# Feed-forward of a hybrid attention layer: inverse root moved behind the up products, row sums by a matrix of ones, first splits moved into attention

## What was changed

Three things are changed. (1) Half of the mixed rows (four of eight tiles, the gated linear attention's) and the first output weight unit are split by VectorE during attention, into buffers of their own; the other four tiles are split one by one, and the first product waits for each as it comes to it. (2) h is x1 times the factor alone; the shift enters as two more columns of the products' moving operand (288 becomes 290), one per segment of tokens. The inverse root multiplies the outputs of the up products, and the two extra columns come in as biases of the silu and of the gate. (3) The sums of squares are formed by a 128x128 matrix of ones, so that each partition holds the sum of every token; GpSimd takes the power -0.5 of the whole 128x288 tile, with no diagonal and no spreading matmul. In the final norm, ScalarE and GpSimd form three of eight output tiles, and the output DMAs alternate between two queues.

```diff
@@ ring
+    if u == LATE_UNITS[0]:
+        return g.first_out[part is g.w_lo][:, :]
@@ attention, VectorE
+                def ahead_of_output(j):
+                    rows, (hi, lo), u = g.mixT[:, 0:GH, :], (a[:, 0:GH, :] for a in g.mix_parts), LATE_UNITS[0]
+                    if j == 1:
+                        dve.tensor_copy(hi, rows).then_inc(s.mix_hi0, 1)
+                    if j == 2:
+                        dve.wait_ge(s.mix_hi0, 1)
+                        dve.tensor_tensor(lo, rows, hi.bitcast(F32), ALU.subtract)
+                    if j == 3:
+                        unit_arrived(dve, g, u)
+                        dve.tensor_copy(ring_at(g, u, g.w_hi), staged(g, u)).then_inc(s.w_hi, 1)
+                    if j == 4:
+                        ring_low(dve, g, u)
@@ feed-forward, ScalarE
-                act.activation(mix_hi[:, :, :], g.mixT[:, :, :], ACT.Copy).then_inc(s.mix_hi, 1)
+                for k in range(GH, KC):
+                    act.activation(mix_hi[:, k, :], g.mixT[:, k, :], ACT.Copy).then_inc(s.mix_hi, 1)
+                def scaled(ct):
+                    act.wait_ge(s.x1, ct + 1)
+                    for c, r0, r1 in SEGMENTS:
+                        last = act.activation(h[:, ct, r0:r1], x1[:, ct, r0:r1], ACT.Copy, scale=factor_of(g, 1, c, ct))
+                    last.then_inc(s.h2, 1)
+                    act.wait_ge(s.h2, ct + 1)
+                    act.activation(h_hi[:, ct, 0:ROWS], h[:, ct, :], ACT.Copy).then_inc(s.h2_hi, 1)
+                act.activation(h_hi[:, :, ROWS:WIDE], shifts(g, 1), ACT.Copy).then_inc(s.shift_hi, 1)
...
-                        act.activation(silu[:, i % 2, :], bank[4 * (i % 2)][:, 0:ROWS], ACT.Silu).then_inc(s.silu, 1)
+                        act.wait_ge(s.up_rows, i + 1)
+                        for c, r0, r1 in SEGMENTS:
+                            last = act.activation(silu[:, i % 2, r0:r1], silu[:, i % 2, r0:r1], ACT.Silu, bias=bias[:, i % 2, 0, c:c + 1])
...
+                for ct in range(BY_DVE, KC):
+                    act.activation(h[:, ct, :], x2[:, ct, :], ACT.Copy, scale=g.n_gain[:, 2, ct:ct + 1]).then_inc(s.x2_gain, 1)
@@ feed-forward, VectorE
-                    for i, (r0, rows) in enumerate(ROW_TILES):
-                        last = dve.tensor_scalar(ms[0:rows, i:i + 1], sums[i][0:rows, 0:1], 1.0 / D_MODEL, EPS, ALU.mult, ALU.add)
...
-                        last = dve.tensor_scalar(diag[0:rows, i, 0:rows], g.ident[0:rows, 0:rows], rs[0:rows, i:i + 1], None, ALU.mult)
+                    dve.tensor_scalar(ms[:, :], sums, 1.0 / D_MODEL, EPS, ALU.mult, ALU.add).then_inc(s.row_ms, 1)
...
-                        dve.tensor_tensor(gated[:, i % 2, :], silu[:, i % 2, :], bank[4 * (i % 2) + 1][:, 0:ROWS], ALU.mult).then_inc(s.gated, 1)
+                        dve.tensor_copy(bias[:, i % 2, 0, :], up_bank(i, 0)[:, ROWS:WIDE])
+                        dve.tensor_tensor(silu[:, i % 2, :], up_bank(i, 0)[:, 0:ROWS], rs[:, :], ALU.mult).then_inc(s.up_rows, 1)
...
+                        dve.tensor_copy(bias[:, i % 2, 1, :], up_bank(i, 1)[:, ROWS:WIDE]).then_inc(s.gate_bias, 1)
+                        dve.tensor_tensor(gated[:, i % 2, :], up_bank(i, 1)[:, 0:ROWS], rs[:, :], ALU.mult).then_inc(s.gate_rows, 1)
...
+                            last = dve.scalar_tensor_tensor(gated[:, i % 2, r0:r1], gated[:, i % 2, r0:r1], bias[:, i % 2, 1, c:c + 1], silu[:, i % 2, r0:r1], ALU.add, ALU.mult)
@@ feed-forward, GpSimd
-                        last = pool.tensor_tensor(rs[0:rows, i:i + 1], ms[0:rows, i:i + 1], g.neg_half[0:rows, 0:1], ALU.pow)
+                    pool.tensor_tensor(rs[:, :], ms[:, :], g.neg_half[:, 0:1].to_broadcast([P, ROWS]), ALU.pow).then_inc(s.row_rs, 1)
+                for ct in range(BY_DVE, KC):
+                    pool.wait_ge(s.x2_gain, ct - BY_DVE + 1)
+                    pool.tensor_tensor(y[:, ct, :], h[:, ct, :], rs[:, :], ALU.mult).then_inc(s.y_last, 1)
@@ feed-forward, TensorE
-                        last = pe.matmul(sums[i][0:rows, 0:1], sq[:, ct % 2, r0:r0 + rows], g.ones[:, 0:1], start=ct == 0, stop=ct == KC - 1)
+                    pe.matmul(sums, g.ones[:, :], sq[:, ct, :], start=ct == 0, stop=ct == KC - 1).then_inc(s.row_sum, 1)
...
-                for ct in range(4, KC):
-                    row_sum(0, ct)
-                spread(0)
...
+                        if i == 0 and j == 0:
+                            for ct in range(4, KC):
+                                row_sum(0, ct)
```

More of the change, by code:

```diff
@@ L58 @@
 STRIPS = P // STRIP
+WIDE = ROWS + 2
 def need(eng, sem, value):
@@ L203, in ring_free @@
         need(eng, g.s.own, (n - 4) * (N_OWN + 1))
-    elif LATE_NO[u] >= W_RING:
+    elif LATE_NO[u] > W_RING:
         kind, n = LATE_UNITS[LATE_NO[u] - W_RING]
@@ L265, in modulation, with shifts @@
     last.then_inc(s.factor, 1)
+def shifts(g, which):
+    return g.mod[:, 3 * which * KC:(3 * which + 1) * KC, :]
 def shift_of(g, which, c, k):
@@ L1671, in upfront @@
                         piece(0, i)
+                def ahead_of_output(j):
[10 more added lines that the diff above has]
+                        ring_low(dve, g, u)
                 def part(v, j, n):
+                    if v == 2:
+                        ahead_of_output(j)
                     for w, i in pieces_at(v, j):
@@ L1809, in feed_forward @@
         bank = [stack.enter_context(nc.psum_tensor(f"f_p{n}", [P, 512], F32)) for n in range(8)]
-        rstd = bank[6][:, 0:ROWS]
-        sums = (bank[4], bank[5], bank[7])
-        xT, mix_hi, mix_lo, h = g.over_rows_late
+        sums = bank[7][:, 0:ROWS]
+        xT, sq, h = g.over_rows_late
+        mix_hi, mix_lo = g.mix_parts
         x1 = sb("x1", [P, KC, ROWS])
[L1814 to L1818, removed]
+        ms, rs = (sb(n, [P, ROWS]) for n in ("ms", "rs"))
+        h_hi = sb("h_hi", [P, KC, WIDE], F32R)
+        h_lo = sb("h_lo", [P, KC, WIDE], F32R)
+        bias = sb("bias", [P, 2, 2, 2])
         silu = sb("silu", [P, 2, ROWS])
@@ L1822, in feed_forward, with finished @@
         gated_lo = sb("gated_lo", [P, NF, ROWS], F32R)
+        BY_DVE = KC - 3
         x2 = x1
         y = x2
+        up_bank = lambda i, j: bank[4 * (i % 2) + j]
+        def finished(eng, ct):
+            if ct < BY_DVE:
+                eng.wait_ge(s.y, ct + 1)
+            else:
+                eng.wait_ge(s.y_last, ct - BY_DVE + 1)
         with nc.Block() as block:
@@ L1833, in _ @@
                     load_unit(sp, g, n)
-                for ct in range(KC):
-                    sp.wait_ge(s.y, ct + 1)
+                for ct in range(0, KC, 2):
+                    finished(sp, ct)
                     sp.dma_start(g.y_T[ct * P:(ct + 1) * P, :], y[:, ct, :]).then_inc(s.y_out, 16)
@@ L1840, in _, with square @@
             def _(act):
-                act.activation(mix_hi[:, :, :], g.mixT[:, :, :], ACT.Copy).then_inc(s.mix_hi, 1)
-                def square(n, rows, ct, done):
+                for k in range(GH, KC):
+                    act.activation(mix_hi[:, k, :], g.mixT[:, k, :], ACT.Copy).then_inc(s.mix_hi, 1)
+                def square(rows, ct, done):
                     act.wait_ge(done, ct + 1)
-                    need(act, s.row_sum, n * KC + ct - 1)
-                    act.activation(sq[:, ct % 2, :], rows[:, ct, :], ACT.Square).then_inc(s.sq, 1)
-                for n in range(4 + 2):
+                    act.activation(sq[:, ct, :], rows[:, ct, :], ACT.Square).then_inc(s.sq, 1)
+                def scaled(ct):
[5 more added lines that the diff above has]
+                    act.activation(h_hi[:, ct, 0:ROWS], h[:, ct, :], ACT.Copy).then_inc(s.h2_hi, 1)
+                act.wait_ge(s.factor, 2)
+                act.activation(h_hi[:, :, ROWS:WIDE], shifts(g, 1), ACT.Copy).then_inc(s.shift_hi, 1)
+                for n in range(1, 4 + 2):
                     if n < 5:
@@ L1853, in _ @@
                         for ct in (2 * n - 4, 2 * n - 3):
[L1854 to L1864, removed]
+                            scaled(ct)
+                        for ct in (2 * n - 4, 2 * n - 3):
+                            square(x1, ct, s.x1)
                 for j in range(NF + 2):
@@ L1869, in _ @@
                         i = j - 1
-                        act.wait_ge(s.up, 2 * i + 1)
-                        need(act, s.gated, i - 1)
-                        act.activation(silu[:, i % 2, :], bank[4 * (i % 2)][:, 0:ROWS], ACT.Silu).then_inc(s.silu, 1)
+                        act.wait_ge(s.up_rows, i + 1)
+                        for c, r0, r1 in SEGMENTS:
+                            last = act.activation(silu[:, i % 2, r0:r1], silu[:, i % 2, r0:r1], ACT.Silu, bias=bias[:, i % 2, 0, c:c + 1])
+                        last.then_inc(s.silu, 1)
                     if 0 <= j - 2 < NF:
@@ L1880, in _ @@
                     if n >= 4 and n % 2:
-                        square(1, x2, (n - 5) // 2, s.x2)
+                        ct = (n - 5) // 2
+                        need(act, s.row_sum, KC)
```

(95 more changed lines are left out.)

## What the kernel has to compute

```python
def rms_norm(x, g):
    xf = x.astype(F32)
    y = xf * lax.rsqrt(jnp.mean(xf * xf, axis=-1, keepdims=True) + EPS)
    return (y * g.astype(F32)).astype(x.dtype)

def swiglu(h, w1, w3, w2):
    return (jax.nn.silu(h @ w1) * (h @ w3)) @ w2

def block(...):
    sh1, sc1, g1, sh2, sc2, g2 = adaln_params(cond, ada_w, ada_b)
    ...
    x = x + g1[:, None, :] * out          # out: heads' outputs @ w_out
    h = modulate(rms_norm(x, n2), sh2, sc2)   # h * (1 + sc2) + sh2
    x = x + g2[:, None, :] * swiglu(h, w1, w3, w2)
    ...
y = rms_norm(x, final_g)
```

## The kernel as it stood

| | |
|---|---|
| measured, three runs | 964.84, 979.33, 979.54 us (median 979.33) |
| profiled execution | 974.38 us; span of its slowest core 972.8 us |
| busy, slowest core | PE 801.2 us (82%), DVE 466.1, ACT 394.0, POOL 219.1 |
| last matmul of attention / first of the output projection | about 680 / 691.33 us |
| granted clock 680 to 690, 730 to 740, 750 to 760 us | 0.50, 0.50, 1.00 |
| 48 matmuls of an up unit, 760 to 800 us | about 6.2 us |
| longest waits of PE for weights' low part | 16.2 us in 2 waits, the longest 11.6 us |

### Its profile

One profiled execution on the slowest core, in us unless ns is written; L12 is line 12 of the kernel. 1 busy time (PEld: TensorE's weight loads), 2 busy tenths in 40 slices (PEclk: granted clock), 3 DMA queues, 4 the chain that ended last, 5 costly groups with the idle time before them and its releaser, 6 DMA issues. The chain is left out here.

```text
span 972.8 us, 15495 instructions; the slowest of 8 cores (955.2 to 972.8 us)
## 1 busy us (share of the span) xinstructions
PE 801.2 (82%) x5052; PEld 707.4 (73%) x5052; DVE 466.1 (48%) x822; ACT 394.0 (41%) x667; POOL 219.1 (23%) x201
## 2 busy tenths in 40 slices
PE   2648999999998863979684789996588999998995
PEld 1347898888887763757672467774587999998995
DVE  1063357866776572151453555653435445543442
ACT  0265465434433251441220347784326434432331
POOL 0033254433432000110231048886000000000000
PEclk9999888888899865778895579999697999998998
DMA  8971367545344125442144820000432444443541
GB/s 243 333 248 55 98 191 220 152 139 173 115 135 131 44 87 157 152 157 103 58 160 141 270 82 1 1 1 0 135 130 86 157 156 166 173 147 99 169 150 49
DMA packets 44940, 128.05 MB, mean 132 GB/s; under 512 B 6464, under 2 KB 27456, under 8 KB 36288
## 3 DMA queue, kind: packets, MB, share of 16 engines
q1 hardware_dynamic: 43632, 126.84, 41.0%
q10 hardware_dynamic: 1232, 0.24, 0.2%
HBM read 117.11 MB, written 9.96 MB: 131 GB/s over the span
## 5 line engine op out<-in xcount | busy, mean ns | idle before, releaser
L224 DVE TENSOR_TENSOR w_lo<-stage,w_hi 128x2048 fp32r<-128x2048 f32 (+1 forms) x44 | 90.0, 2050 | 71.7 <-ACT w_hi L218 71.7
L218 ACT ACTIVATE w_hi<-stage 128x2048 fp32r<-128x2048 f32 (+1 forms) x44 | 75.5, 1720 | 110.7 <-PE f_p L84 110.7
L82 PE MATMUL f_p<-f_h_hi,w_hi 128*128 128x288 f32 x352 | 105.4, 300 | 3.8 <-DVE f_h_lo L1919 3.4
L83 PE MATMUL f_p<-f_h_lo,w_hi 128*128 128x288 f32 x352 | 105.0, 298 | 0.0
L84 PE MATMUL f_p<-f_h_hi,w_lo 128*128 128x288 f32 x352 | 104.9, 298 | 0.0
L1601 POOL TENSOR_TENSOR t_tlo<-t_prob,t_thi 128x1024 fp32r<-128x1024 f32 (+1 forms) x38 | 87.3, 2313 | 64.9 <-ACT t_thi L1631 64.8
L82 PEld LDWEIGHTS f_p<-f_h_hi,w_hi 128*128 128x128 f32 x352 | 67.2, 191 | 5.8 <-issue 5.8
L1951 POOL TENSOR_TENSOR f_rs<-f_ms,neg_half 128x1 f32<-128x1 f32 (+1 forms) x6 | 3.2, 548 | 287.1 <-DVE f_ms L1896 287.1
L83 PEld LDWEIGHTS f_p<-f_h_lo,w_hi 128*128 128x128 f32 x352 | 67.4, 192 | 0.0
L84 PEld LDWEIGHTS f_p<-f_h_hi,w_lo 128*128 128x128 f32 x352 | 67.3, 191 | 0.0
L1646 DVE TENSOR_REDUCE t_mx<-t_pm 128x1 f32<-128x512 f32 x64 | 42.8, 688 | 38.0 <-PE t_pm L1711 37.0
(11 more groups left out here) (364 smaller groups left out, 2216.1 us busy)
## 6 DMA issues: line engine op xcount, KB each, us to landing
stage<-up_units SPq DMA_DIRECT2D x22, 1024.0 KB, 5.1
stage<-ada_units SPq DMA_DIRECT2D x13, 1024.0 KB, 5.9
stage<-down_units SPq DMA_DIRECT2D x16, 704.0 KB, 4.2
a_xs<-x_rows SPq DMA_DIRECT2D x18, 512.0 KB, 4.3
a_x<-x_tiles SPq DMA_DIRECT2D x18, 512.0 KB, 4.1
a_xm<-x_rows SPq DMA_DIRECT2D x14, 512.0 KB, 4.7
first_units<-ada_units SPq DMA_DIRECT2D x6, 1024.0 KB, 23.8
stage<-in_units SPq DMA_DIRECT2D x5, 1024.0 KB, 12.0
```

Source lines behind the costliest of these rows:

```text
L82: pe.matmul(out, ah, bh, start=first, stop=False, skip_group_check=skip)
L83: pe.matmul(out, ah, bl, start=False, stop=False, skip_group_check=skip)
L218: act.activation(ring_at(g, u, g.w_hi), staged(g, u), ACT.Copy).then_inc(g.s.w_hi, 1)
L224: dve.tensor_tensor(ring_at(g, u, g.w_lo), staged(g, u), ring_at(g, u, g.w_hi).bitcast(F32), ALU.subtract).then_inc(g.s.w_lo, 1)
```

## Forecast, written ahead of the run

TensorE was taken to set the feed-forward's pace: -7 (first product), -14 (second hole), +2 (columns, down products), +28 (first root's stall), +26 (second root), -2 (output), sum +33 us on 975: 1007 us, range 943 to 1018 us.

## Timing with the edit

Change in run time: +7.5%.

The changed kernel takes 1052.75 us (median of 5 runs, 1038.10 to 1064.20) where the kernel before takes 979.54 us (median of 5, 964.84 to 982.26). The ratio is 1.0753, 95% interval 1.0636 to 1.087: slower by some 73 us. (Ratios and intervals leave out the runs in which one die ran at a lower clock than the other; the medians are over all runs.) The profiled execution of the changed kernel took 1052.37 us, span 1050.8 us (before: 974.38 and 972.8 us).

What follows compares the result with a forecast made beforehand.

Steps and rivals of the forecast that it cites:

- level of 975 us: The whole kernel's starting time, to which the prediction added its sum of +33 us to reach 1007 us.
- both terms of the root: GpSimd's power: TensorE stalls some 28 us before the third up unit; the final norm's power adds 26 us at the end.
- the output: At the kernel's end: forming the output by three engines and sending it over two queues was to return 2 us.
- The rival it named: GpSimd's power: cost per column falls away over a long row, 3 us in all, about 953 us; faster by over 2%: 0.43.
- free idle time in attention: First hole: splits done during attention fit VectorE's idle time, so the feed-forward's first product starts earlier, 7 us gained.
- the second hole: Between row sums and first up product, with low clock after: 11 us and 5 us gained, 2 given back, 14 us net.
- 5 us of low clock: Part of the second hole: the first up product would no longer run at the lower clock, 5 us gained.

## Afterwards

### Why the prediction was wrong, and what held

The prediction was 1007 us with a range of 943 to 1018 us; the kernel took 1052.75 us. Its direction, slower, was right, and so was its main mechanism, a stall of TensorE at the first root and an exposed second one. The size of both was not, and two smaller terms came out the other way. (Its level of 975 us and its sum of 33 us make 1008, not 1007 us.)

**Main cause.** The inverse root became one power -0.5 of a 128x288 tile on GpSimd, 46.2 us each time, twice, both on the path that sets the end. With both powers replaced by a multiplication, and nothing else touched, the kernel took 960.96 us in place of 1052.75; with only the second kept it took 1007.28 us. So each costs some 46 us. On every core the feed-forward took 357 to 359 us with both powers, 311 to 314 with one and 265 to 268 with none, against 289 to 291 before the change. The loss of 73 us is those 92 us less what the rest of the change and the dropped old root save.

**The step that failed: the price of the power.** The prediction took 107 ns per column from the difference between a power of two columns (793 ns) and one of four (1007 ns), and came to 31 us for 288 columns. Measured are 46.2 us, 160 ns per column. Two neighbouring small widths gave a slope a third too low. The trace of the kernel before had a warning, the root of one column:

```profile
L1951 POOL TENSOR_TENSOR f_rs<-f_ms,neg_half 128x1 f32<-128x1 f32 x4 | 2.1, 552 | 287.1 <-DVE f_ms L1896 287.1
```

From one to two columns the price rises by 241 ns, from two to four by 107 ns each: the points lie on no straight line, and by estimate the steeper slope would have given some 69 us for 288 columns. The measured 46.2 us lie between the two. Put 46.2 us into the prediction's own sum, and both terms of the root grow by 15 us: +63 us in place of +33 us, +70 us with the 7 us that attention became longer, and +73 us with the output, which returned nothing (both below); measured are +73 us. The plain exponent tile and the broadcast one cost the same (1012 and 1007 ns at four columns), so the operand is not the reason.

**The rival it named is refuted.** The strongest way to a faster kernel was that the price per column falls away over a long row, to 3 us for the whole, with 953 us in all. A range that reached down to 943 us for it was still too low at the top. The rival's time was near that of a kernel in which the operation is cheap: with the multiplication 960.96 us was measured (median; the shortest run took 945.93 us).

The Trainium skill ("GPSIMD Engine Reference", section "Elementwise — side-by-side cycle accounting") has 4497 ns for a two-input add of 2048 columns on this engine; by that figure 288 columns are by estimate 0.6 us, and the sum would have come out at the rival's end. The multiplication of 128x288 agrees (667 ns). The power doesn't: 46224 ns, about 70 times as much for the same shape and operands.

**The two terms of the root.** The stall of TensorE at the third up unit was forecast at 28 us and was 43.8 us long: the first power ended at 776.67, then came row scaling, silu, the ScalarE copy and the VectorE subtraction of the next weights, and the product went on at 782.63. That chain behind the root had been foreseen. The prediction's own figures, 31 us of power of which 12 are covered, leave 19 us, so its 28 us must hold some 9 us for that chain, which it doesn't write out. Measured are 46.2 us, of which 8.4 were covered, and 6.0 us behind it. The two small misses nearly cancel, and the 15 us too little are the power's. TensorE did fall to the lower granted clock (0.50 from 746 us on) and began again with products at half speed. The Trainium skill ("Advanced Engine Details and Errata", section "Clock Domains") says that the array's clock is gated to 1.2 GHz when idle; the trace agrees, 0.50 of 2.4 GHz with no matmul running. At the end, 26 us more were forecast before the 2 us that the output gives back; from the second root's start to the last instruction it went from 11.0 to 54.2 us, 43.2 us more. Of these, 41.9 us are the root (46.3 in place of 4.4 us until VectorE forms the first output tile).

**The output returned nothing.** From that first tile to the end, the kernel before took 6.7 us and the changed one 7.9 us: 1.2 us more, where 2 us less had been forecast. VectorE alone formed eight tiles in 3.5 us; now it takes 3.9 us for five, with ScalarE and GpSimd forming the other three, and the kernel with the multiplication has the same 3.9 us. VectorE now reads the root from a tile of its own (`f_rs`) instead of a product's result (`f_p`), and GpSimd works beside it; which of the two makes a tile dearer was not tried.

**The second error: free idle time in attention.** The prediction said that the extra VectorE work during attention has idle time to go into, and gained 7 us from an earlier first product. The first product did come 0.2 us after the feed-forward's start, where it had been 8.4 us. But attention grew from 81.0 to 88.1 us. VectorE was busy 40.9 of 68 us there before (566 to 634 us), which looks like much room. But in the 18.1 us into which the 8.2 us of extra work went it was busy 15.1 us already, and the stretch became 25.2 us long. It reduces score pieces that TensorE's next matmuls wait for. A copy or subtraction of 1.4 to 3.0 us in front of a reduction of 0.7 us holds them up. Two kernels without the power show it: with the splits in attention TensorE's waits for the reductions came to 10.1 us, longest 2.5 us, without them to 4.5 us, longest 0.5 us; attention took 88.2 against 81.1 us, and the whole 960.96 against 960.34 us (shortest runs 945.93 and 948.33 us). This part of the change is worth nothing that these runs can tell from their spread.

**What held: the second hole.** The up products were forecast to start some 18 us sooner after the feed-forward's start: 7 us for the earlier first output product and 11 us because the root no longer stands ahead of them. They started after 31.9 us in place of 50.5 us, 18.6 us sooner (20 us on six of the eight cores). Of the rest, 5 us of low clock were to go, and 2 us to come for row sums among the products and 2 us for the two extra columns and the longer way into the down products: 1 us less. With the multiplication in place of the power, the stretch from the first up product to the second root's start was 227.8 us (722.88 to 950.72), against 228.4 us before: 0.6 us less. That is the sum of these terms; none of them was measured by itself. The extra VectorE work per up unit did fit: in 120 us of up products of that kernel TensorE was busy throughout and VectorE 79.6 us, where it had been 59.1 us.

**Where 73 us come from.** Attention +7, start to first up product -19, from there to the second root +44, the end +43: 76 us between the slowest cores of the two traces, 73 us between the medians.

### What to carry to other kernels

Before an operation is widened from a few columns to hundreds, measure it at the new width, or at one near it: a small price in a small tile (1007 ns for four columns) hides a per-column price that nobody has paid yet. Keep a costly function on its compact form, one value per token, and spread the result with a cheap operation: here the three column powers took 1.6 us, and the diagonal and the matmul to spread them some 2.4 us more, against 46.2 us for the power of the spread tile. And idle time of an engine is free only if nobody waits for what it does next: look at the very stretch that gets the extra work (3.0 us idle of 18.1) and at the gaps between its dependent pieces (about 0.46 us here), not at a busy share over a longer time.

### What the runs showed of the hardware that was not expected

The power on GpSimd costs 160 to 172 ns per column from 32 columns on, and as much on 32 partitions as on 128 (10507 and 10519 ns at 64 columns). Between 8 and 32 columns it isn't proportional: 1799, 4760 and 5410 ns for 8, 16 and 32. Why 16 columns are so dear stays open. Each of these widths ran once per core, and the eight cores hold the mean squares of different tokens. They agree within 5 ns up to 64 columns and, as the mean of two powers, at 288 (46220 to 46222 ns), so among these mean squares the price didn't follow the values. At 128 columns alone they spread, from 21253 to 22037 ns, and why stays open; values of another size were not tried.

A multiplication of the same 128x288 tile by the same operand takes 667 ns on the same engine, where the power takes 46224 ns.
